# First mixer's norms: summing squares over chunks on GpSimd ahead of one matmul, from the third tile on

### What is the reference?

```python
def rmsnorm(x, g):
    xf = x.astype(jnp.float32)
    inv = lax.rsqrt(jnp.mean(xf * xf, axis=-1, keepdims=True) + EPS)
    return (xf * inv).astype(x.dtype) * g

for layer in range(DEPTH):
    sh1, sc1, g1, sh2, sc2, g2 = ada_modulation(c, ada_w[layer], ada_b[layer])
    h = rmsnorm(x, norm_mix_g[layer]) * (1.0 + sc1) + sh1
    if layer % 2 == 0:
        p = jnp.einsum('bsd,de->bse', h, w_in0[j])     # 1024 -> 3584
        ...                                            # gated convolution and HGRN2
        y = jnp.einsum('bse,ed->bsd', jnp.concatenate([y_a, y_b], axis=-1), w_out0[j])
    else:
        ...                                            # chunked spatial gating
    x = x + g1 * y
    h = rmsnorm(x, norm_ffn_g[layer]) * (1.0 + sc2) + sh2
    hid = jnp.square(jax.nn.relu(jnp.einsum('bsd,df->bsf', h, w_ff1[layer])))
    x = x + g2 * jnp.einsum('bsf,fd->bsd', hid, w_ff2[layer])
return rmsnorm(x, final_g)
```

### What does the change do?

For the tiles from the third on (t >= 2), `sq0` writes each square as f32 into a ring of three places, where chunk 0 goes to the accumulator. GpSimd adds the other chunks to it one after the other (`addP`); the seventh add writes the sum as bf16, and `N0` is a single matmul with the matrix of ones. The ring and the sum lie where the tile's `hT` will be written later. From the fourth chunk on `sq0` also waits for the add that frees its place. GpSimd's order gets the 42 adds between its loads `ada`.

```diff
+        self.addP = sem("addP")
...
     hT = [view(144 * KB, [8, TT], BF16), view(72 * KB, [8, TT], BF16)]
+    nq = [view(144 * KB, [3, TT]), view(72 * KB, [3, TT])]
+    nq3 = [view(150 * KB, [TT], BF16), view(78 * KB, [TT], BF16)]
...
         def N0(t):
-            w.wait_ge(g.sq, 8 * t + 8)
+            if t < 2:
+                w.wait_ge(g.sq, 8 * t + 8)
+            else:
+                w.wait_ge(g.addP, 7 * (t - 2) + 7)
             b = bank_of["N", t] = bank(g.lnN, t + 1)
-            sum8(b, hT[t % 2]).then_inc(g.pN, 1)
+            if t < 2:
+                sum8(b, hT[t]).then_inc(g.pN, 1)
+            else:
+                mm(ps[:, b, :], onesD[:], nq3[t % 2], True, True).then_inc(g.pN, 1)
...
             else:
-                s, v = nring(0, t, c, 0)
+                s, val = nring(0, t, c, 0)
                 w.wait_ge(g.pQ, 4 * (t - 2) + 4)
-                ins = w.on(act(hT[t % 2][:, c, :], xr[:, s, :], AF.Square), g.xl[s], v)
+                if c > 2:
+                    w.wait_ge(g.addP, 7 * (t - 2) + c - 2)
+                ins = w.on(act(nq[t % 2][:, 2 if c == 0 else c % 2, :], xr[:, s, :], AF.Square), g.xl[s], val)
             ins.then_inc(g.sq, 1)
...
+        def addP(t, c):
+
+            q = nq[t % 2]
+            w.wait_ge(g.addP, 7 * (t - 2) + c - 1)
+            w.on(e.tensor_tensor(out=nq3[t % 2] if c == 7 else q[:, 2, :], in0=q[:, c % 2, :], in1=q[:, 2, :], op=ALU.add),
+                 g.sq, 8 * t + c + 1).then_inc(g.addP, 1)
...
-        m0w(WF, 4); m0w(WG, 6); m0w(WQ, 3); ada(0); m0o(0); ada(1); m0o(1); ada(2); ada(3); ada(4); ada(5); ada(6)
-        ada(7); ada(8); ada(9); ada(10); ada(11); ada(12); ada(13); ada(14); ada(15); f1w(0, 0); f1w(0, 1); f1w(0, 2)
...
+        m0w(WF, 4); m0w(WG, 6); m0w(WQ, 3); ada(0); m0o(0); ada(1); m0o(1); ada(2); addP(2, 1); addP(2, 2); addP(2, 3)
+        addP(2, 4); addP(2, 5); addP(2, 6); addP(2, 7); ada(3); ada(4); ada(5); addP(3, 1); addP(3, 2); addP(3, 3)
+        ada(6); addP(3, 4); addP(3, 5); ada(7); addP(3, 6); addP(3, 7); ada(8); ada(9); addP(4, 1); addP(4, 2)
+        addP(4, 3); ada(10); addP(4, 4); addP(4, 5); addP(4, 6); addP(4, 7); ada(11); addP(5, 1); addP(5, 2)
+        addP(5, 3); ada(12); addP(5, 4); addP(5, 5); addP(5, 6); addP(5, 7); ada(13); addP(6, 1); addP(6, 2)
+        addP(6, 3); ada(14); addP(6, 4); addP(6, 5); addP(6, 6); addP(6, 7); ada(15); addP(7, 1); addP(7, 2)
+        addP(7, 3); addP(7, 4); addP(7, 5); addP(7, 6); addP(7, 7); f1w(0, 0); f1w(0, 1); f1w(0, 2); f1w(0, 3)
```

More of the change, by code:

```diff
@@ L1849, in gpsimd_program @@
         a0(0); a0(1); a0(2); a0(3); a0(4); a0(5); a0(6); a0(7); m0w(WV, 5); m0w(WC, 1); m0w(WH, 2); m0w(WB, 0)
-        m0w(WF, 4); m0w(WG, 6); m0w(WQ, 3); ada(0); m0o(0); ada(1); m0o(1); ada(2); ada(3); ada(4); ada(5); ada(6)
-        ada(7); ada(8); ada(9); ada(10); ada(11); ada(12); ada(13); ada(14); ada(15); f1w(0, 0); f1w(0, 1); f1w(0, 2)
-        f1w(0, 3); f2w(0, 0); f2w(0, 1); f2w(0, 2); f2w(0, 3); f1w(0, 7); f1w(0, 4); f1w(0, 5); f1w(0, 6); f2w(0, 7)
-        f2w(0, 4); f2w(0, 5); f2w(0, 6); ada(16); ada(17); ada(18); ada(19); ada(20); ada(21); ada(22); ada(23)
@@ new lines, in gpsimd_program @@
+        addP(7, 3); addP(7, 4); addP(7, 5); addP(7, 6); addP(7, 7); f1w(0, 0); f1w(0, 1); f1w(0, 2); f1w(0, 3)
+        f2w(0, 0); f2w(0, 1); f2w(0, 2); f2w(0, 3); f1w(0, 7); f1w(0, 4); f1w(0, 5); f1w(0, 6); f2w(0, 7); f2w(0, 4)
+        f2w(0, 5); f2w(0, 6); ada(16); ada(17); ada(18); ada(19); ada(20); ada(21); ada(22); ada(23); ada(24); ada(25)
+        ada(26); ada(27); ada(28); ada(29); ada(30); ada(31); ada(32); ada(33); ada(34); ada(35); ada(36); ada(37)
+        ada(38); ada(39); m1w(2); m1w(3); m1w(0); m1w(1); m1o(0); m1o(1); f1w(1, 0); f1w(1, 1); f1w(1, 2); f1w(1, 3)
@@ L1860, in sync_program @@
+        f2w(1, 0); f2w(1, 1); f2w(1, 2); f1w(1, 4); f2w(1, 3); f1w(1, 5); f1w(1, 6); f2w(1, 4); f1w(1, 7); f2w(1, 5)
+        f2w(1, 6); f2w(1, 7)
     def sync_program(e):
```

### Where does the old version spend its time?

One profiled execution on the slowest core, in us unless ns is written; L12 is line 12 of the kernel. 1 busy time (PEld: TensorE's weight loads), 2 busy tenths in 40 slices (PEclk: granted clock), 3 DMA queues, 4 the chain that ended last, 5 costly groups with the idle time before them and its releaser, 6 DMA issues.

```text
span 2848.1 us, 36960 instructions; the slowest of 8 cores (2819.8 to 2848.1 us)
## 1 busy us (share of the span) xinstructions
PE 2714.3 (95%) x13953; PEld 1266.1 (44%) x14229; DVE 1415.4 (50%) x2609; ACT 1274.4 (45%) x2027; POOL 80.1 (3%) x99
## 2 busy tenths in 40 slices
PE   3999999979999999999999999988999999999998
PEld 1444444434444444444444444433444444444443
DVE  1788888873323323323233788862435435335243
ACT  3788888772323313213224676742424324224232
POOL 1000000000000000000000000000000000000000
PEclk8999999989999999999999999998999999999999
DMA  9885555498514034032067467779011011011000
GB/s 179 130 180 127 134 134 134 115 169 172 112 26 89 33 57 89 16 74 75 12 119 138 138 179 210 199 163 190 1 60 60 1 59 60 1 59 60 1 30 30
DMA packets 171121, 271.45 MB, mean 95 GB/s; under 512 B 11072, under 2 KB 84544, under 8 KB 170944
## 3 DMA queue, kind: packets, MB, share of 16 engines
q1 hardware_dynamic: 86480, 194.61, 22.7%
q0 software_dynamic: 84464, 74.45, 19.0%
HBM read 276.37 MB, written 67.11 MB: 121 GB/s over the span
## 4 chain that ended last, share of the span: by engine, by line
PE 85%; DMA 6%; ACT 5%; DVE 2%; issue 2%; SPq 0%; DVEq 0%; another core or an unknown queue 0%; ACTq 0%; POOLq 0%
PE ps L373 85%; ACT sb_arena L779 4%; DMA sb_arena<-ada_w 2%; DMA xs<-sb_arena 1%; DMA sb_arena<-xs 1%; ACT L776 1%; DVE sb_arena L1184 1%; DMA sb_arena<-x 1%; DVE sb_arena L1181 1%; DMA sb_arena<-w_in 1%; SPq L1864 0%; PE ps L377 0%; DVE sb_arena L1470 0%; DVE sb_arena L1261 0%
## 5 line engine op out<-in xcount | busy, mean ns | idle before, releaser
L373 PE MATMUL ps<-sb_arena 128*128 128x512 bf16 (+3 forms) x12918 | 2669.2, 365 | 71.6 <-ACT sb_arena L779 20.6
L373 PEld LDWEIGHTS ps<-sb_arena 128*128 128x128 bf16 (+1 forms) x13185 | 1221.8, 98 | 1486.7 <-issue 70.8
L1181 DVE TENSOR_TENSOR sb_arena<-sb_arena 128x512 bf16<-128x512 bf16 (+4 forms) x1266 | 684.6, 554 | 782.9 <-ACT sb_arena L779 757.9
L779 ACT ACTIVATE sb_arena<-ps 128x512 bf16<-128x512 f32 (+1 forms) x705 | 412.5, 596 | 1087.0 <-PE ps L373 970.8
L1184 DVE SCALAR_TENSOR_TENSOR sb_arena<-ps,sb_modc,sb_arena 128x512 f32<-128x512 f32 x384 | 286.6, 749 | 503.5 <-PE ps L373 465.3
L779 ACT ACTIVATE sb_arena<-sb_arena 128x512 f32<-128x512 f32 (+5 forms) x736 | 401.4, 578 | 259.1 <-DVE sb_arena L1184 79.6
L779 ACT ACTIVATE sb_arena<-sb_arena,sb_modc,sb_s1c 128x512 bf16<-128x512 f32 x256 | 200.0, 808 | 113.1 <-DVE sb_arena L1181 94.4
L776 ACT ACT_TABLE_LOAD x120 | 154.0, 1283 | 2.1
L1184 DVE SCALAR_TENSOR_TENSOR sb_arena<-sb_arena,sb_vcol 128x512 f32<-128x512 f32 x128 | 90.8, 747 | 10.0 <-ACT sb_arena L779 9.8
L1181 DVE TENSOR_TENSOR sb_arena<-ps,sb_arena 128x512 f32<-128x512 f32 (+1 forms) x128 | 87.0, 682 | 16.7 <-PE ps L373 15.8
L1184 DVE SCALAR_TENSOR_TENSOR sb_arena<-sb_arena,ps 128x128 f32<-128x128 f32 x256 | 86.7, 344 | 12.0 <-PE ps L373 8.2
(11 more groups left out here) (39 smaller groups left out, 198.0 us busy)
## 6 DMA issues: line engine op xcount, KB each, us to landing
sb_arena<-x SPq DMA_DIRECT2D x160, 256.0 KB, 6.4
sb_arena<-xs SPq DMA_DIRECT2D x160, 256.0 KB, 4.6
sb_arena<-xs SPq DMA_DIRECT2D x72, 512.0 KB, 6.5
xs<-sb_arena SPq DMA_DIRECT2D x128, 256.0 KB, 4.7
sb_arena<-w_ff POOLq DMA_DIRECT2D x32, 1024.0 KB, 21.1
sb_arena<-ada_w POOLq DMA_DIRECT2D x48, 512.0 KB, 9.0
xs<-sb_arena SPq DMA_DIRECT2D x32, 512.0 KB, 2.9
out<-sb_arena SPq DMA_DIRECT2D x32, 512.0 KB, 2.7
```

The costliest lines, as they stand in the source:

```text
L373: ins = e.matmul(out, lhsT, rhs, start=start, stop=stop, skip_group_check=skip)
L779: return e.activation(out=out, in_=in_, func=func, **kw)
L1181: return e.tensor_tensor(out=out, in0=in0, in1=in1, op=op)
```

### What were the times without the change?

| | before |
|---|---|
| median of 3 runs | 2923.38 us |
| the 3 runs | 2923.38, 3052.06, 2852.05 us |
| the profiled execution: time | 2849.72 us |
| the profiled execution: span of the slowest core | 2848.1 us |
| busy in the span: TensorE / VectorE / ScalarE / GpSimd | 95% / 50% / 45% / 3% |

### What was expected?

The prediction took the first mixer to be bound by TensorE: 9.7 to 10.4 us saved, less 2 us for waits and a slowed VectorE, gain about 8 us on 2,850, so 2,842 us, range 2,826 to 2,930 us.

### Faster or slower?

The edit hardly moved the run time (+0.39%).

| | before | after |
|---|---|---|
| median | 2987.72 us (6 runs, 2850.59 to 3149.85) | 2864.02 us (6 runs, 2859.57 to 2865.47) |
| ratio to before, undisturbed runs of both | 1 | 1.0039, 95% interval 1.0029 to 1.005 |
| profiled execution, time and span | 2849.72 and 2848.1 us | 2859.57 and 2858.0 us |

The median of before is raised by disturbed executions, which the ratio leaves out: the change made the kernel slower by 0.39%, about 11 us. Run again, on the chip of the last two experiments, it gave 1.0048 (1.0032 to 1.0064).

The account below looks back on a forecast made before the run.

Parts of the forecast that it names:

- That the change takes 42 matmuls off TensorE, 9.7 to 10.4 us, and nearly all of it reaches the end: First mixer, six tiles: seven of eight norm matmuls go, 9.7 to 10.4 us of TensorE, nearly all reaching the end.
- That waits and a slowed VectorE would cost 2 us together: First mixer: 2 us allowed for waits that reach TensorE and for VectorE being slowed.
- ScalarE's loss: A tile's fourth square waits for the first add: perhaps 1 us a tile.
- the 101 us in which ScalarE idles from 60 to 600 us: ScalarE's idle time in the first mixer, 101 us, against which its loss of perhaps 1 us a tile was set.
- VectorE's slowing: First mixer: VectorE being slowed, given no size of its own within the 2 us allowed.
- The strongest way to slower: GpSimd adds take 2.7 us, ScalarE stands still nearly 15 us a tile: 89 us less 10 gained, 2,929 us; slower 0.04.
- the 1 to 2 us assumed: Length assumed for one GpSimd add of 128x512 f32, of which no row had an example.
- That the last add is done before the norm's matmul: A tile's last square stands ahead of two V projections, so the last add should be done before the norm's matmul.
- the range given (2,826 to 2,930 us): Range for the kernel's time, wider upwards because the three times of before spread from 2,852 to 3,052 us.
- the direction: Faster: a gain of about 8 us, 0.3% less; chances faster by over 2% 0.02, within 2% 0.94, slower 0.04.

Follow-up runs that it names:

- the last two experiments: One matmul in place of eight with full GpSimd adds nobody waits for, 1.0014 of before; the change with short adds but hand-overs as long as its own, 1.0013.

### Why was the prediction wrong?

The main cause: the 42 adds put on GpSimd cost the first mixer 17 to 19 us (the change's 1.0039 and 1.0048 against 0.9981 with one matmul and no adds), over three times the 5 us that the matmuls taken out gave back. They cost it by two roads of about the same weight: while GpSimd adds, VectorE's instructions are held up; and ScalarE's squares wait for the adds. Both come from the adds' length, 1.27 us in f32.

| kernel, against before | adds hold VectorE | squares and norm wait for adds | ratio | 95% interval |
|---|---|---|---|---|
| one matmul in place of eight, no adds | no | no | 0.9981 | 0.9969 to 0.9992 |
| one matmul, full adds that nobody waits for | yes | no | 1.0014 | 1.0003 to 1.0024 |
| one matmul, short GpSimd instructions, waits as long as the change's | no | yes | 1.0013 | 1.0002 to 1.0024 |
| the change, same chip as the two above | yes | yes | 1.0048 | 1.0032 to 1.0064 |

From the first row, holding VectorE costs 0.33% (9 us) and the waits 0.32% (9 us). Less the 0.19% saved that makes +0.46%; the change measured +0.48% beside those two runs and +0.39% in its first runs. The first row is from another chip than the others, each ratio against runs of before on its own chip, so each share is known to about 0.16% either way (the root of the two half-widths, squared and added). The waits' share may be a little large, as ScalarE waited 7.7 us in that run and 5.4 to 6.0 us in the change; VectorE's may be a little small, as its busy time grew by 11 us there (1415.4 to 1426.8) and by 15 to 17 us in the change.

The traces split in the same way. In the mean of the eight cores, from 120 to 600 us, TensorE waits for VectorE and for ScalarE 4.9 and 3.6 us with one matmul and no adds, 13.0 and 4.3 us with adds that nobody waits for, 5.4 and 9.8 us with long waits and short instructions. The mixer's last norm sum starts at 643.7, 652.6 and 653.2 us, and in the two profiles of the change at 656.7 and 662.7.

**That the change takes 42 matmuls off TensorE, 9.7 to 10.4 us, and nearly all of it reaches the end: over-sized.** With eight matmuls cut to one and nothing else changed, the kernel took 0.19% less, about 5 us (2 to 9 by the interval). TensorE's waits on VectorE from 120 to 600 us rose in that run from 0.8 to 4.6 us (0.7 to 4.9 in the mean of the cores), so some 4 us of the saving turned into waiting for VectorE. TensorE, busy for 97% of that stretch, had an engine that feeds it close behind.

**That waits and a slowed VectorE would cost 2 us together: this step failed; they cost about 18 us, nine times that.** The prediction foresaw both and allowed next to nothing for them. ScalarE's loss was sized well: about 1 us a tile for six tiles, and the squares waited 6.0 us for GpSimd. The error was to set it against the 101 us in which ScalarE idles from 60 to 600 us. That idle time stands mostly where ScalarE waits for TensorE or VectorE; what comes behind a square that waits comes late all the same. With that wait alone and VectorE undisturbed, TensorE's waits on ScalarE rose to 9.8 us, from 2.6 with one matmul and no adds, and the kernel ended 9 us later. Of these waits 6.1 us, in place of 2.6, stand ahead of the 128x64 matmuls, which read the recurrence's state as ScalarE copies it, in its order between and behind the squares.

**VectorE's slowing was named, without a number.** It is the larger surprise of the trace. With full adds that nobody waits for, the 128x256 products went from 0.418 to 0.546 us in the mean, TensorE waited 14.6 us on VectorE in place of 4.6, and the kernel took 9 us more than without the adds. From before to after, VectorE's busy time over the whole span grew by 14.9 us, and VectorE had no work added. The Trainium skill says it in "SBUF — State Buffer", section "Who interferes with whom": a VectorE instruction with two inputs in SBUF contends with a GpSimd instruction that reads SBUF, and the one that comes second waits until the first is done. The trace agrees, with an instruction of 0.75 us at 1.63 beside an add, while those of 128x128 with an input in PSUM kept their 0.34 us.

**The strongest way to slower, adds of 2.7 us with nothing absorbed, 89 us: right in kind, wrong in size.** An add took 1.27 us, within the 1 to 2 us assumed. That the last add is done before the norm's matmul held but for one wait of 1.2 us. The time was inside the range given (2,826 to 2,930 us), which says little, as the range was made wide for the spread of before; the direction was wrong.

Ruled out by the trace of after: late loads behind the adds in GpSimd's order (TensorE waited 2.6 us for them, 3.5 before) and the clock (0.99 granted from 60 to 600 us, 1.00 before, where a hundredth of 540 us is at most half the loss and six of the eight cores show none). And with all waits and the order kept but adds of 0.25 us, the kernel took 0.9988 of before: handing over 42 times does not cost it.

### What carries over to other kernels?

An idle engine is not a free one: ask which other engine's instructions its work will hold up (here GpSimd's adds held VectorE's instructions with both inputs in SBUF, 0.75 us becoming 1.63) and which in-order queue will wait for its answer, and price both at full length where the stage has three engines over 80% busy. Idle time of the waiting engine seems to pay for a wait only if it stands behind the wait and ahead of the next hand-over; this fits the runs and was not tested by itself. What decided here was length, of the single GpSimd instruction for VectorE and of the whole hand-over for ScalarE: with adds of half the columns, which leave half of each sum out, the change was no slower than before (0.9993, 0.9982 to 1.0005).

### What did the hardware show?

- An add on GpSimd took 0.25 us at 32 columns of f32, 0.73 at 256 and 1.27 at 512 (medians), 2.1 ns a column; VectorE's take 0.685 us at 512. Reading the same constant for both inputs, 512 columns took 1.04 us.
- By the records of after from 120 us to the mixer's end, 12 of 60 of VectorE's 128x256 products met an add, by 30% or more of their length, and took 1.12 us in the mean against 0.417 for the others; 7 of 54 of its scalar-tensor-tensor instructions took 1.41 against 0.744. One tensor-scalar instruction, with a single input in SBUF, took 1.22 beside an add against 0.42. Summed over all groups, the excess is 15.6 us, as much as the growth of its busy time.
- VectorE holds GpSimd as well: of the six seventh adds of after, which the norm's matmul waits for, three started 0.1 us behind a VectorE scan of 1.22 us and took 2.19 us, where the quickest took 1.26.
- GpSimd instructions of 0.25 us held nobody to speak of: with 210 of them VectorE's busy time over the span grew by 0.8 us (1415.4 to 1416.2).
